# A decoder layer on one core: a negation rewritten, a batch of squares and four transposes moved by one step, four masks moved from VectorE to GpSimd

## The chip, the cores and the metric

The kernel runs on 1 core of one Trainium2 chip. The metric is the device time of one execution in microseconds (us); lower is better. A core has TensorE (PE; its weight loads are listed as PEld), VectorE (DVE), ScalarE (ACT), GpSimd (POOL), SyncE (SP, which issues most DMAs), an SBUF that all of them read and a PSUM of eight banks ("bank" in the rows) that TensorE writes.

## What is computed

One decoder layer for 512 tokens of width 1024: a modulated norm, a token mixer, an output projection, a second norm, and a PEER channel mixer that scores 128 x 128 experts. The mixer has two groups of four heads. The first is causal differential attention with ALiBi, the second a gated DeltaNet in chunks. What matters here, cut from the reference:

```python
# differential attention, per block of 128 queries
p = jax.nn.softmax(s + bias[None, :, None], axis=-1)
pd = p[:, :, 0] - lam * p[:, :, 1]
outs.append(jnp.einsum("bhqk,bkhd->bqhd", pd.astype(v.dtype), vb))
...
# DeltaNet: q and k are l2-normalised; the chunk needs the solution of a unit lower triangular system
kg = l2_norm(qkv[..., G:2 * G].reshape(B, S, GDN_HEADS, GDN_HEAD_DIM))
L = jnp.where(strict, jnp.einsum("bhnid,bhnjd->bhnij", k_beta, k) * decay, 0.0)
rhs = jnp.concatenate([v_beta, k_beta * jnp.exp(g)[..., None]], axis=-1)
sol = lax.linalg.triangular_solve(L, rhs, left_side=True, lower=True, unit_diagonal=True)
```

## The kernel before

Each engine has a stream of its own, written by hand in program order; semaphores join them. An engine works its stream strictly in that order, so one instruction that waits holds up all that is queued behind it on that engine. Weights come as tiles of 128 x 1024 floats. ScalarE rounds a tile to its high part (`hi`, L716), GpSimd subtracts it to get the low part (`lo`, L611), and TensorE multiplies three times (L1129 to L1131, 24 products of 512 columns for a tile).

**Attention and projections run together**, in 18 steps s = 0 to 17 (loops at L836, L1256 and L1813). In step s TensorE multiplies weight tile 10 + s, then makes the scores of unit s (16 units: 4 heads times 4 query blocks), the transposes of unit s-1 (L1205) and the value product of unit s-2 (L1220). VectorE adds the bias and takes two row maxima of unit s (`biased`, L1764), negates them (L1768, 128 x 2 elements), works on the short convolution of a DeltaNet tile (`conv`, L1703 and L1706), and forms the difference of the two softmaxes (`difference`, L1774 to L1779), which the transposes wait for. ScalarE takes the exponentials of unit s (`exps`, L824; they need the negated maxima), copies the transposed unit s-1 (`copy_t`, L834), and in steps 10 and 14 also applies Silu to four DeltaNet tiles (L856) and squares them into `l2r` (L862): K in step 10, Q in step 14. TensorE sums the K squares over partitions ahead of the value product of unit 10 (`SUMS_AT`, L1214, in step 12) with one-column products, and the Q squares in step 16.

**The inverse.** The triangular systems of four tiles t (four heads each, 128 x 512) are inverted by levels, in steps n = 0 to 19 (level n // 4, tile n % 4) and four joining steps. In step n TensorE issues the product P(n) = `LM` times `Tm` (`level_p`, L1337), the product T(n-1) (`level_t`, L1350) and the transposes of step n-2 (`t_transposes`, L1362). ScalarE copies the results to `PM` and `TT`; VectorE subtracts T(n) from `Tm` (`updated`, L1889) and masks `LT` into `LM` for step n+4 (`masked`, L1861). Extra work is hung on some steps by tuples of step numbers: `QK_STEPS` (6 to 9) for the products of Q and K (L1310), which VectorE multiplies by decays (`decayed_qk`, L1855), and `VK_STEPS` (10, 12, 14, 16) for the transposes of V and K of a tile (`vk_transposes`, L1319 and L1321). VectorE scales those three ways (`scaled_vk`, L1881 to L1883). The transposes use the two PSUM banks that the Q-K products used, so the first waits for the last `decayed_qk`, and each later one for the `scaled_vk` before it. At the first VK step VectorE also scales 16 head sums (L1916), and ScalarE rounds weight tile 29 (`hi`).

Before step 0 VectorE makes `LT` of the four tiles in two pairs: `level_factors` (L1839), `first_level` (L1842), `first_inverse` (L1845) and the four first-level masks (L1861). `LM` lies over half of the activations, so the first mask waits until the last projection tile is done (`s_used` at T_OUT). TensorE needs `first_inverse` for its first transposes (L1289) and the mask for P(0) to P(3).

GpSimd, in this stretch, does the `lo` of tiles 10 to 27, one memset (L625), then, when the last Q-K product is out, four products of Q with its decays (L631) and the `lo` of tiles 28 and 29.

After the inverse come the scan over chunks, the output projection, the query projection, and the 256 expert tiles (down L1129 to L1131 in loops, up L1564 to L1568).

Of the kernel before, what the change touches and what calls it, by code (L numbers as in the profile page):

```python
# [98 lines left out]
def build(nc, x, c, mod_tiles, mod_bias_col, gain_cols, in_tiles,  # L99
# [6 lines left out]
    with ExitStack() as ctx:  # L106
        def sem(name):
            return ctx.enter_context(nc.semaphore(name))
# [105 lines left out]
        def mask4(m):  # L214
            return masks[:, m, :].unsqueeze(1).to_broadcast([P, H, P])

        def by_head(ap):
            return ap.rearrange("p (h n) -> p h n", h=H)
# [9 lines left out]

        asm = small[:, 40:52].rearrange("p (s v) -> p s v", s=2)
        rx = small[:, 56:60]  # L230

        G_BETA, G_Y, G_AY, G_SP, G_LNB, G_A, G_DEC, G_BEXP, G_LOG = range(9)
        G_C, G_B = G_Y, G_AY

        QK_STEPS = (6, 7, 8, 9)
        VK_STEPS = (10, 12, 14, 16)
        V_STEPS = (6, 7, 8, 9)
        CONV_STEPS = {10: (2, 3, 4, 5), 11: (5, 6, 7, 8)}
        CROW_STEPS = (1, 4, 5)
# [139 lines left out]
        s_vt = sem("gdn_vk_transposed")  # L379
        s_vtd = sem("gdn_qk_and_vk_scaled")  # L380
        s_lm = sem("inv_masked")
        s_pp = sem("inv_P")
        s_pc = sem("inv_P_copied")
        s_tt = sem("inv_update")
# [205 lines left out]
        def _(pool):  # L590
            g = nc.gpsimd
            g.memset(ident[:], 0.0)
            g.memset(ones[:], 1.0)
            g.memset(small[:, 0:1], EPS)
            g.iota(xij[:, 0, :], pattern=[[0, P]], base=0, channel_multiplier=1)
            g.iota(xij[:, 1, :], pattern=[[1, P]], base=0, channel_multiplier=0)
            g.iota(rel[:], pattern=[[-1, 512]], base=384, channel_multiplier=1,
# [26 lines left out]
            pool.wait_ge(s_sc, H * NB)  # L624
            g.memset(zeros[:], 0.0).then_inc(s_zm, 1)  # L625

            pool.wait_ge(s_kg, 2 * NB)
            pool.wait_ge(s_ce, NB)
            for t in range(NB):
# [76 lines left out]
        def _(act):  # L706
# [129 lines left out]
            for s in range(T_OUT - SLOT0):  # L836
                if s <= H * NB:
                    hi(SLOT0 + s + 2)
                if SLOT0 + s < T_GDN:
                    kq_copy(SLOT0 + s)  # L840
                if s == H * NB:
                    act.wait_ge(s_used, T_OUT - 1)
                    sc.copy(v_copy[10][:], bank[T_OUT % 2][:]).then_inc(s_vc, 1)
                    act.wait_ge(s_oa, SUMS_AT + 1)
                    sc.activation(k_sums, k_sums, ACT.Ln, bias=eps_t).then_inc(s_l2r, 1)
                    act.wait_ge(s_l2, 1)
                    sc.activation(q_sums, bank[2][:, 0:16], ACT.Ln, bias=eps_t).then_inc(s_l2r, 1)
                if s < H * NB:
                    exps(s)
                if 1 <= s <= H * NB:  # L850
                    copy_t(s - 1)
                if s in (10, 14):
                    g = (s - 10) // 4
                    c0 = GDN_ORDER[4 * g]
                    act.wait_ge(s_conv, 4 * g + 4)
                    sc.activation(qkvT[:, c0:c0 + 4, :], qkvT[:, c0:c0 + 4, :],  # L856
                                  ACT.Silu).then_inc(s_silu, 1)
                    if g == 0:
                        act.wait_ge(s_modu, 40)
                    act.wait_ge(s_silu, g + 1)  # L860
                    for n in range(c0, c0 + 4):
                        sc.activation(l2r[:, n, :], qkvT[:, n, :], ACT.Square).then_inc(s_sq, 1)  # L862
# [252 lines left out]
        def _(pe):  # L1115
# [208 lines left out]

            def level_p(n):
                t = n % NB
                pe.wait_ge(s_lm, n + 1)
                if n < NB:
                    pe.wait_ge(s_td, n + 1)
                    if n == 1:  # L1330
                        pe.wait_ge(s_vc, 2)
                else:
                    pe.wait_ge(s_tm, n - NB + 1)
                if n >= 2:
                    pe.wait_ge(s_pc, n - 1)
                for h in range(H):
                    last = mm(bank[t % 2][:, hs(h)], LM[:, t, hs(h)], Tm[:, t, hs(h)], start=True, stop=True)  # L1337
                last.then_inc(s_pp, 1)
# [260 lines left out]
        def _(dve):  # L1599
# [152 lines left out]
            def biased(i):  # L1752
# [12 lines left out]
                                           in1=bias[:, h % 2, 512 - n:512], scale=1.0, scalar=-3e38,  # L1765
                                           op0=ALU.add, op1=ALU.max, accum_out=asm[:, i % 2, m:m + 1])
                v.drain()
                ts(asm[:, i % 2, 2:4], asm[:, i % 2, 0:2], -1.0, None, ALU.mult).then_inc(s_mx, 1)  # L1768

            def difference(i):  # L1770
                n = (i % NB + 1) * P
# [64 lines left out]
            def level_factors(t):  # L1836
                dve.wait_ge(s_kg, t + 1)
                dve.wait_ge(s_de, t + 1)
                tt(LT[:, t, :], E[:, t, :], bank[GRAM_BANK[t]][:], ALU.mult)  # L1839

            def first_level(t):
                tt(by_head(TT[:, t, :]), by_head(LT[:, t, :]), mask4(M_FIRST), ALU.mult)  # L1842
# [13 lines left out]

            def masked(n):
                k, t = divmod(n, NB)
                if k >= 1:
                    dve.wait_ge(s_pp, n - NB + 1)  # L1860
                tt(by_head(LM[:, t, :]), by_head(LT[:, t, :]), mask4(MT + 1 + k), ALU.mult).then_inc(s_lm, 1)  # L1861

            for t0 in (0, 2):
                pair = (t0, t0 + 1)
                for t in pair:
                    level_factors(t)
                v.drain()
                for t in pair:
                    first_level(t)
                v.drain()  # L1870
                for t in pair:
                    first_inverse(t)
                if t0 == 0:
                    dve.wait_ge(s_used, T_OUT)
                for t in pair:
                    masked(t)
            c_args(0)

            def scaled_vk(t):
# [465 lines left out]
```

## Time and profile before

| | |
|---|---|
| time, median of 3 runs | 1721.79 us (1718.48 to 1722.74) |
| the profiled execution | 1721.86 us, of which its span is 1720.1 us |
| busy: TensorE, VectorE | 1681.6 us (98%), 1226.4 us (71%) |
| busy: ScalarE, GpSimd | 694.4 us (40%), 915.1 us (53%) |
| attention with projections (18 steps) | about 87 to 235 us of the span |
| the inverse, to the last join | about 235 to 305 us |
| expert tiles | from about 500 us to the end |

The span is the profiled part of one execution. A busy TensorE is one with a matrix product in flight, and it is nearly always that, so time is to be found in its few idle moments, and in the stretches in which its granted clock is the lower of its two levels, 1.2 instead of 2.4 GHz (in the rows, 1.00 is the full clock, averaged over the stretch). A row of the timeline gives the start, the duration, the engine, the line and the tiles of one instruction or of some equal ones in a row; in brackets stands how long the engine was idle before it and what ended that.

### The profile page before, as it was taken

What the parts mean: (1) busy time and instruction counts of PE and PEld (TensorE: products, weight loads), DVE (VectorE), ACT (ScalarE), POOL (GpSimd) and SP (SyncE); (2) the same over time, 40 slices, a digit from 0 to 9 for tenths busy, and PEclk for the clock granted to TensorE, in tenths of its full rate; (3) what the DMA queues carried; (4) which work ended last, traced back from release to release, by engine and by line L of the source; (5) the groups of instructions that cost most, each with busy time, mean ns of one, the idle gap of its engine ahead of it and who ended that gap; (6) DMA issues with size and microseconds to landing.
All of it is one profiled execution on the core that took longest, in us unless ns stands there. A gap on an engine that the chain in (4) does not pass through costs nothing.

```text
span 1720.1 us, 25791 instructions
## 1 busy us (share of the span) xinstructions
PE 1681.6 (98%) x8004; PEld 1400.6 (81%) x8004; DVE 1226.4 (71%) x3007; ACT 694.4 (40%) x1042; POOL 915.1 (53%) x715
## 2 busy tenths in 40 slices
PE   6999999989999999999999999999999999999998
PEld 5777799878888888888888888888888888888886
DVE  7878767445588798776877642223888888888886
ACT  5453555453342233444444443333333333333333
POOL 0233202222355766667666776664676777767730
PEclk9999999999999999999999999999999999999999
DMA  9832195033236444444444444448999999999994
GB/s 357 315 140 74 50 399 226 33 140 110 86 109 241 147 147 147 147 147 143 143 143 144 143 146 147 143 144 299 351 344 378 354 373 370 359 374 351 387 344 153
DMA packets 149364, 376.22 MB, mean 219 GB/s; under 512 B 32048, under 2 KB 64944, under 8 KB 146096
## 3 DMA queue, kind: packets, MB, share of 16 engines
q1 hardware_dynamic: 114480, 308.04, 50.1%
q0 software_dynamic: 34816, 67.41, 10.9%
q8 instruction: 25, 0.41, 0.1%
q14 instruction: 43, 0.35, 0.1%
HBM read 312.25 MB, written 63.11 MB: 218 GB/s over the span
## 4 chain that ended last, share of the span: by engine, by line
PE 90%; DVE 5%; ACT 2%; DMA 1%; issue 1%; DVEq 1%; SPq 0%; ACTq 0%
PE bank L1129 16%; PE bank L1131 16%; PE bank L1130 16%; PE bank L1564 10%; PE bank L1568 10%; PE bank L1566 10%; PE bank L1350 1%; PE bank L1337 1%; PE bank L1524 1%; DMA g_in<-gate_scratch 1%; DVE modr L1636 1%; DVE small L1768 1%; PE bank L1229 0%; PE bank L1241 0%; PE bank L1220 0%
## 5 line engine op out<-in xcount | busy, mean ns | idle before, releaser
L672 POOL DMA_INDIRECT gate_scratch<-merged,idx_cell x384 | 434.3, 1131 | 210.4 <-issue 108.0
L1129 PE MATMUL bank<-act_hi,whi 128*128 128x512 f32 x1312 | 514.5, 392 | 1.6 <-POOL wlo L611 1.2
L1131 PE MATMUL bank<-act_hi,wlo 128*128 128x512 f32 x1312 | 511.1, 390 | 0.0
L1130 PE MATMUL bank<-act_lo,whi 128*128 128x512 f32 x1312 | 511.0, 390 | 0.0
L2041 DVE TENSOR_TENSOR wlo<-raw,whi 128x1024 fp32r<-128x1024 f32 x247 | 302.0, 1223 | 226.5 <-ACT whi L1037 224.6
L1564 PE MATMUL bank<-whi,chi 128*128 128x512 f32 x768 | 298.8, 389 | 0.8 <-DVE clo L2218 0.8
L1566 PE MATMUL bank<-wlo,chi 128*128 128x512 f32 x768 | 298.8, 389 | 0.0
L1568 PE MATMUL bank<-whi,clo 128*128 128x512 f32 x768 | 298.8, 389 | 0.0
L1129 PEld LDWEIGHTS bank<-act_hi,whi 128*128 128x128 f32 x1312 | 246.9, 188 | 52.6 <-POOL wlo L611 1.3
L1131 PEld LDWEIGHTS bank<-act_hi,wlo 128*128 128x128 f32 x1312 | 246.6, 188 | 51.5
L1130 PEld LDWEIGHTS bank<-act_lo,whi 128*128 128x128 f32 x1312 | 246.8, 188 | 50.0
L690 POOL DMA_INDIRECT rows<-in_expert_tiles,idx_row x128 | 174.8, 1366 | 103.7 <-DVE ysp L2233 78.8
L611 POOL TENSOR_TENSOR wlo<-raw,whi 128x1024 fp32r<-128x1024 f32 x38 | 95.6, 2520 | 245.8 <-ACT whi L716 245.8
L1043 ACT ACTIVATE aout<-bank 128x512 f32<-128x512 f32 x128 | 76.6, 599 | 370.2 <-PE bank L1131 358.5
L1074 ACT CAST chi<-coef 128x384 fp32r<-128x384 f32 x128 | 65.6, 513 | 323.3 <-PE bank L1568 174.6
L681 POOL DMA_INDIRECT asp<-act_scratch,idx_act x128 | 158.2, 1236 | 56.4 <-issue 38.4
L2233 DVE SCALAR_TENSOR_TENSOR ysp<-rows,csp,ysp 128x1024 f32<-128x1024 f32 x127 | 163.3, 1285 | 11.8
L1564 PEld LDWEIGHTS bank<-whi,chi 128*128 128x128 f32 x768 | 144.2, 188 | 31.0 <-issue 1.2
L1568 PEld LDWEIGHTS bank<-whi,clo 128*128 128x128 f32 x768 | 144.2, 188 | 30.0
L1566 PEld LDWEIGHTS bank<-wlo,chi 128*128 128x128 f32 x768 | 144.2, 188 | 29.8
L1037 ACT CAST whi<-raw 128x1024 fp32r<-128x1024 f32 x128 | 133.4, 1043 | 1.0 <-DMA raw<-in_expert_tiles 0.7
L1088 ACT CAST whi<-raw 128x1024 fp32r<-128x1024 f32 x125 | 131.1, 1049 | 0.0
(364 smaller groups left out, 1854.8 us busy)
## 6 DMA issues: line engine op xcount, KB each, us to landing
raw<-in_expert_tiles SPq DMA_DIRECT2D x256, 512.0 KB, 3.7
act_scratch<-aout SPq DMA_DIRECT2D x128, 256.0 KB, 2.2
gate_scratch<-zeros SPq DMA_DIRECT2D x24, 1024.0 KB, 21.8
a_in<-act_scratch SPq DMA_DIRECT2D x128, 192.0 KB, 6.8
g_in<-gate_scratch SPq DMA_DIRECT2D x128, 192.0 KB, 6.5
modr<-in_mod_tiles SPq DMA_DIRECT2D x28, 512.0 KB, 7.9
raw<-in_in_tiles SPq DMA_DIRECT2D x28, 512.0 KB, 6.5
raw<-in_query_tiles SPq DMA_DIRECT2D x16, 512.0 KB, 3.4
```

Of the source, the lines that this page charges most:

```text
L672: g.indirect_dma_start(out=gate_cells, out_offset=bass.IndirectOffsetOnAxis(ap=idx_cell[:, b, k:k + 1], axis=0), in_=merged[:, b, k:k + 1] ...
L681: g.indirect_dma_start(out=asp[:, k:k + 1], out_offset=None, in_=act_cells, in_offset=bass.IndirectOffsetOnAxis(ap=idx_act[:, k:k + 1], ax ...
L690: g.indirect_dma_start(out=rows[:, k % ROWS, :], out_offset=None, in_=expert_rows, in_offset=bass.IndirectOffsetOnAxis(ap=idx_row[:, k:k + ...
L1037: sc.copy(whi4[:, n % WSLOT, :], raw[:, n % RAW, :]).then_inc(s_hi, 1)
L1129: mm(out_bank[:], whi[:, slot, w], act_hi[:, k, :], start=(k == 0), stop=False)
L1130: mm(out_bank[:], whi[:, slot, w], act_lo[:, k, :], start=False, stop=False)
L1131: last = mm(out_bank[:], wlo[:, slot, w], act_hi[:, k, :], start=False, stop=(k == KD - 1))
L1564: mm(o, chi[:, j % WSLOT, a], whi4[:, j % WSLOT, w], start=start, stop=False, skip_group_check=True)
L1566: mm(o, chi[:, j % WSLOT, a], wlo4[:, j % WSLOT, w], start=False, stop=False, skip_group_check=True)
L1568: return mm(o, clo[:, j % WSLOT, a], whi4[:, j % WSLOT, w], start=False, stop=stop, skip_group_check=True)
L2041: tt(wlo4[:, n % WSLOT, :], raw[:, n % RAW, :], whi4[:, n % WSLOT, :].bitcast(F32), ALU.subtract).then_inc(s_lo, 1)
L2233: stt(out=ysp[:], in0=rows[:, k % ROWS, :], scalar=c, in1=ysp[:], op0=ALU.mult, op1=ALU.add).then_inc(s_axpy, 1)
```

## The change

Four edits. (1) The negated maxima are made as zero minus maximum: a two-input subtraction from a pair of zeros (`none2`, filled once at the start by GpSimd) in place of a multiplication by -1. (2) The squares of K move from ScalarE's step 10 to its step 11, behind that step's exponentials and copy; Silu stays in step 10, the squares of Q in step 14. (3) `VK_STEPS` becomes (11, 13, 15, 17); with it move, on VectorE, the scaling L1916 and `scaled_vk`, and on ScalarE the `hi` of tile 29 and the roots of the head sums. (4) The four first-level masks move from VectorE to GpSimd, behind its memset and ahead of the Q products; GpSimd takes over the wait for the last projection tile, and P(0) to P(3) wait for a semaphore of their own.

```diff
+        none2 = small[:, 52:54]
...
-        VK_STEPS = (10, 12, 14, 16)
+        VK_STEPS = (11, 13, 15, 17)
...
+            g.memset(none2, 0.0)
...
             g.memset(zeros[:], 0.0).then_inc(s_zm, 1)
 
+            pool.wait_ge(s_used, T_OUT)
+            for t in range(NB):
+                pool.wait_ge(s_lt, t + 1)
+                g.tensor_tensor(by_head(LM[:, t, :]), by_head(LT[:, t, :]), mask4(MT + 1), ALU.mult
+                                ).then_inc(s_lm0, 1)
...
                     if g == 0:
                         act.wait_ge(s_modu, 40)
+                if s in (11, 14):
+                    g = (s - 11) // 3
+                    c0 = GDN_ORDER[4 * g]
                     act.wait_ge(s_silu, g + 1)
                     for n in range(c0, c0 + 4):
                         sc.activation(l2r[:, n, :], qkvT[:, n, :], ACT.Square).then_inc(s_sq, 1)
...
             def level_p(n):
                 t = n % NB
-                pe.wait_ge(s_lm, n + 1)
                 if n < NB:
+                    pe.wait_ge(s_lm0, n + 1)
                     pe.wait_ge(s_td, n + 1)
                     if n == 1:
                         pe.wait_ge(s_vc, 2)
                 else:
+                    pe.wait_ge(s_lm, n - NB + 1)
                     pe.wait_ge(s_tm, n - NB + 1)
...
-                ts(asm[:, i % 2, 2:4], asm[:, i % 2, 0:2], -1.0, None, ALU.mult).then_inc(s_mx, 1)
+                tt(asm[:, i % 2, 2:4], none2, asm[:, i % 2, 0:2], ALU.subtract).then_inc(s_mx, 1)
...
-                tt(LT[:, t, :], E[:, t, :], bank[GRAM_BANK[t]][:], ALU.mult)
+                tt(LT[:, t, :], E[:, t, :], bank[GRAM_BANK[t]][:], ALU.mult).then_inc(s_lt, 1)
...
-                if k >= 1:
-                    dve.wait_ge(s_pp, n - NB + 1)
+                dve.wait_ge(s_pp, n - NB + 1)
...
-                if t0 == 0:
-                    dve.wait_ge(s_used, T_OUT)
-                for t in pair:
-                    masked(t)
```

ScalarE's stream at steps 10 and 11, before (L856 is Silu, L862 the squares, L716 the `hi` of tile 23, L824 the exponentials, L834 the copy):

```order
L856 ACT_TABLE_LOAD
L856 ACTIVATE qkvT<-qkvT 128x2048 [waits conv_done]
L862 ACTIVATE l2r<-qkvT 128x512 [waits silu_done,mod_used]
L862 ACTIVATE l2r<-qkvT 128x512 x3
L716 CAST whi<-raw 128x1024 [waits split_used,raw_landed3]
L824 ACT_TABLE_LOAD
L824 ACTIVATE pr,small<-pr,small 128x512 [waits attn_max]
L824 ACTIVATE pr,small<-pr,small 128x512
L834 COPY pT<-bank 128x384 [waits attn_values,attn_transposed]
```

and after the change (its lines are numbered anew: L865 Silu, L874 squares, L725 `hi`, L833, L843):

```order
L865 ACT_TABLE_LOAD
L865 ACTIVATE qkvT<-qkvT 128x2048 [waits conv_done]
L725 CAST whi<-raw 128x1024 [waits split_used,raw_landed3,mod_used]
L833 ACT_TABLE_LOAD
L833 ACTIVATE pr,small<-pr,small 128x512 [waits attn_max]
L833 ACTIVATE pr,small<-pr,small 128x512
L843 COPY pT<-bank 128x384 [waits attn_values,attn_transposed]
L874 ACTIVATE l2r<-qkvT 128x512 [waits silu_done]
L874 ACTIVATE l2r<-qkvT 128x512 x3
```

The `hi` of tile 23 now follows Silu directly, and the squares stand behind the copy.

VectorE's stream around the first VK step, before (L1855 is the last `decayed_qk`, L1861 `masked` of steps 13 and 14, L1889 `updated` of steps 10 and 11, L1916 the scaled head sums, L1881 to L1883 `scaled_vk`):

```order
L1855 TENSOR_TENSOR QKT<-QKT,bank 128x512 [waits gdn_grams,q_decays_exp]
L1861 TENSOR_TENSOR LM<-LT,masks 128x512 [waits inv_P]
L1889 TENSOR_TENSOR Tm<-Tm,bank 128x512 [waits inv_update]
L1916 TENSOR_SCALAR gsm<-gsm 128x4x4 [waits attn_head_squares_then_roots]
L1881 TENSOR_TENSOR vbeta<-bank,gsm 128x512 [waits gdn_vk_transposed]
L1882 TENSOR_TENSOR kbeg<-bank,gsm 128x512
L1883 TENSOR_TENSOR kdec<-bank,gsm 128x512
L1861 TENSOR_TENSOR LM<-LT,masks 128x512 [waits inv_P]
L1889 TENSOR_TENSOR Tm<-Tm,bank 128x512 [waits inv_update]
```

and after (L1868, L1873, L1897, L1924, L1889 to L1891 in the same roles):

```order
L1868 TENSOR_TENSOR QKT<-QKT,bank 128x512 [waits gdn_grams,q_decays_exp]
L1873 TENSOR_TENSOR LM<-LT,masks 128x512 [waits inv_P]
L1897 TENSOR_TENSOR Tm<-Tm,bank 128x512 [waits inv_update]
L1873 TENSOR_TENSOR LM<-LT,masks 128x512 [waits inv_P]
L1897 TENSOR_TENSOR Tm<-Tm,bank 128x512 [waits inv_update]
L1924 TENSOR_SCALAR gsm<-gsm 128x4x4 [waits attn_head_squares_then_roots]
L1889 TENSOR_TENSOR vbeta<-bank,gsm 128x512 [waits gdn_vk_transposed]
L1890 TENSOR_TENSOR kbeg<-bank,gsm 128x512
L1891 TENSOR_TENSOR kdec<-bank,gsm 128x512
```

A mask and an update, those of the next step, now stand ahead of the scaled head sums and of `scaled_vk`.

VectorE's stream at the first level, before (L1839 `LT`, L1842 and L1845 the first level and its inverse, L1861 the masks):

```order
L1845 TENSOR_TENSOR TT<-ident,TT 128x512 x2
L1861 TENSOR_TENSOR LM<-LT,masks 128x512 [waits split_used]
L1861 TENSOR_TENSOR LM<-LT,masks 128x512
L1839 TENSOR_TENSOR LT<-vbeta,bank 128x512 [waits gdn_decay_exp,gdn_grams] x2
L1842 TENSOR_TENSOR TT<-LT,masks 128x512 x2
L1845 TENSOR_TENSOR TT<-ident,TT 128x512 x2
```

and GpSimd's after, from its memset to the `lo` of tiles 28 and 29 (L634 are the masks, L640 the Q products):

```order
L629 MEMSET zeros 128x2048 [waits attn_scores]
L634 TENSOR_TENSOR LM<-LT,masks 128x512 [waits inv_L_ready,split_used]
L634 TENSOR_TENSOR LM<-LT,masks 128x512 [waits inv_L_ready] x3
L640 TENSOR_TENSOR qkvT<-qkvT,egT 128x4x128 [waits q_decays_exp,gdn_grams]
L640 TENSOR_TENSOR qkvT<-qkvT,egT 128x4x128 x3
L615 TENSOR_TENSOR wlo<-raw,whi 128x1024 [waits split_hi_ready] x2
```

On VectorE the second pair's `LT` now follows the first pair's inverse with nothing between them; the masks run beside it on GpSimd.

## Rows read from the trace of the kernel before

**Rows 1.** TensorE's waits by line: in total, times, longest.
```profile
PE bank L1205 <- DVE pr L1779: 2.4, 7, 1.2
...
PE bank L1319 <- DVE QKT L1855: 2.3, 1, 2.3
PE bank L1289 <- DVE TT L1845: 2.1, 1, 2.1
```
**Rows 2.** Stretches: busy PE, PEld, DVE, ACT, POOL; PE's clock; DMA share; GB/s.
```profile
180.00:190.00 10.00, 10.00 (x54) 9.38 (x55) 7.24 (x17) 1.35 (x5) 2.01 (x1) 0.66 0.21 73
...
240.00:250.00 10.00, 9.71 (x73) 9.72 (x74) 7.13 (x17) 6.16 (x18) 0.00 (x0) 0.83 1.01 417
270.00:280.00 10.00, 7.58 (x67) 7.14 (x66) 8.39 (x12) 5.72 (x10) 9.44 (x6) 1.00 0.98 397
```
**Rows 3.** Line L1768, the negation: durations in ns (min/median/max), first and last start.
```profile
L1768 DVE TENSOR_SCALAR small<-small x16: 169/1611/2110, 94.1 to 210.7; 128x2 f32<-128x2 f32 x16
```
**Rows 4.** Timeline of GpSimd in the attention steps.
```profile
81.05 8.10 POOL L611 TENSOR_TENSOR wlo<-raw,whi 128x1024 fp32r<-128x1024 f32 x2 [8.51 <-ACT whi L716]
...
175.39 2.40 POOL L611 TENSOR_TENSOR wlo<-raw,whi 128x1024 fp32r<-128x1024 f32 x1 [8.15 <-ACT whi L716]
...
195.12 2.39 POOL L611 TENSOR_TENSOR wlo<-raw,whi 128x1024 fp32r<-128x1024 f32 x1 [13.11 <-ACT whi L716]
```
**Rows 5.** Timeline of VectorE under GpSimd's instructions.
```profile
88.45 0.72 DVE L1728 TENSOR_TENSOR mrow<-mrow 128x1 f32<-128x1 f32 x1 [3.88 <-ACT mrow L811]
...
195.44 2.10 DVE L1768 TENSOR_SCALAR small<-small 128x2 f32<-128x2 f32 x1
```
**Rows 6.** Timeline of ScalarE, steps 10 and 11.
```profile
170.18 1.91 ACT L856 ACTIVATE qkvT<-qkvT 128x2048 f32<-128x2048 f32 x1
172.18 2.19 ACT L862 ACTIVATE l2r<-qkvT 128x512 f32<-128x512 f32 x4
174.28 1.03 ACT L716 CAST whi<-raw 128x1024 fp32r<-128x1024 f32 x1
```
**Rows 7.** Timeline of VectorE, step 11.
```profile
173.22 0.17 DVE L1768 TENSOR_SCALAR small<-small 128x2 f32<-128x2 f32 x1
...
174.11 2.40 DVE L1706 SCALAR_TENSOR_TENSOR qkvT<-bank,mrow,qkvT 128x511 f32<-128x511 f32 x3
178.18 0.17 DVE L1774 RECIPROCAL small<-small 128x2 f32<-128x2 f32 x1 [1.68 <-ACT pr L824]
```
**Rows 8.** Timeline of VectorE at the first level.
```profile
233.21 1.29 DVE L1845 TENSOR_TENSOR TT<-ident,TT 128x512 f32<-128x512 f32 x2
235.61 1.29 DVE L1861 TENSOR_TENSOR LM<-LT,masks 128x512 f32<-128x512 f32 x2 [1.10 <-PE bank L1131]
...
239.54 1.29 DVE L1845 TENSOR_TENSOR TT<-ident,TT 128x512 f32<-128x512 f32 x2
```
**Rows 9.** Timeline of GpSimd in the inverse: a Q product, `lo` of tiles 28, 29.
```profile
268.93 1.29 POOL L631 TENSOR_TENSOR qkvT<-qkvT,egT 128x512 f32<-128x512 f32 x1 [51.92 <-PE bank L1310]
...
274.31 2.81 POOL L611 TENSOR_TENSOR wlo<-raw,whi 128x1024 fp32r<-128x1024 f32 x1
...
277.08 2.35 POOL L611 TENSOR_TENSOR wlo<-raw,whi 128x1024 fp32r<-128x1024 f32 x1
```
**Rows 10.** Timeline of VectorE in the inverse: mask of step 13, scaled head sums.
```profile
273.29 1.61 DVE L1861 TENSOR_TENSOR LM<-LT,masks 128x512 f32<-128x512 f32 x1
...
276.83 0.32 DVE L1916 TENSOR_SCALAR gsm<-gsm 128x16 f32<-128x16 f32 x1
```
**Rows 11.** Timeline of TensorE in the inverse: products P, second V-K transposes.
```profile
237.17 1.06 PE L1337 MATMUL bank<-Tm,LM 128*128 128x128 f32 x8
...
274.24 1.06 PE L1337 MATMUL bank<-Tm,LM 128*128 128x128 f32 x8
...
276.46 1.06 PE L1337 MATMUL bank<-Tm,LM 128*128 128x128 f32 x8
...
279.00 0.66 PE L1319 MATMUL bank<-ident,qkvT 128*128 128x128 f32 x4
```

More of the change, by code:

```diff
@@ L381, in build @@
         s_lm = sem("inv_masked")
+        s_lm0 = sem("inv_first_level_masked")
+        s_lt = sem("inv_L_ready")
         s_pp = sem("inv_P")
```

## The prediction

> **What bounds the kernel now.** TensorE does, almost throughout, so a saving on another engine counts only where TensorE waits for that engine. The list of its waits is the first view to read [rows 1]: the seven waits for the softmax difference (2.4 us, one of them 1.2), one of 2.3 us for the last Q-K product, one of 2.1 us for the first inverse. These, 6.8 us in all, are the places that the four edits touch. The second view is the granted clock by stretches [rows 2]: 0.66 in 180 to 190 us, behind the 1.2 us wait and the one-column K sums; 0.83 in 240 to 250, behind the 2.1 us wait; but 1.00 in 270 to 280, which holds the 2.3 us wait. At half clock the first stretch loses 10 x 0.34 = 3.4 us of TensorE's work and the second 10 x 0.17 = 1.7. The third view is the timeline of VectorE beside GpSimd, which shows what the two do to each other.
>
> **The negation.** Its 16 instances have a median of 1611 ns and a minimum of 169 [rows 3], for two elements a partition. The difference is a hold: the one at 195.44 starts 0.32 us into a `lo` of GpSimd, which ends at 197.51, and itself ends at 197.54 [rows 4, 5]. The new instruction is a subtraction with two SBUF inputs. The trace has one such of 128 x 1: L1728 starts at 88.45 beside a pair of `lo` that ends at 89.15, lasts 0.72 and ends at 89.17 [rows 4, 5]. It was held as well. So is L1861, also with two SBUF inputs, at 273.29: 1.61 us [rows 10] against 0.65 for one of the pair at 235.61 [rows 8]. I take 0 for this edit. Bounds: 0, and -2.4, the seven waits together, if the hold were gone; a loss is excluded, since the place in the stream stays.
>
> The Trainium skill (SBUF — State Buffer, Who interferes with whom) says that a VectorE instruction with two SBUF inputs contends with a GpSimd instruction that reads SBUF, and by that the sum has the same 0; the trace agrees, with 0.72 us at L1728. The Trainium skill's note in Advanced Engine Details and Errata (VectorE Performance Modes) names only VectorE's 2-port modes as blocked by GpSimd; by that the subtraction would go free, which is the first rival below.
>
> **The squares of K.** Before, 2.19 us of squares [rows 6] stand ahead of the `hi` of tile 23 and the exponentials of unit 11; VectorE then idles 1.68 us for these [rows 7] and TensorE 1.2. Now that `hi` starts behind Silu, at about 172.0, and ends at 173.03; GpSimd follows 0.08 us later, as it did before (175.31 to 175.39 [rows 4, 6]), so at 173.11. VectorE's negation of unit 11 starts at 173.22 [rows 7]. It was free there, because GpSimd's `lo` came late; now `lo` is first by 0.1 us and holds it to 175.5. Convolution follows, from the end of the negation at 173.39 to 176.51 before [rows 7], 3.12 us, so now to 178.6. Then the reciprocal starts at 178.6 where it started at 178.18. The exponentials are no limit: from the end of `hi` (175.31) to their end (178.18) they took 2.9 us with a table load, so from 175.5 at most to 178.4. **+0.4 us.** The squares end some 2.6 us after the exponentials at the latest, beside the difference and the transposes. Bounds: -1.2 (VectorE first at 173.2) and +0.4; what a shorter wait gives back in clock is in rival 2.
>
> **The first-level masks.** Before, VectorE ends the first pair's inverse at 234.50, waits 1.10 us for the last tile and does two masks; the second pair's first inverse is done at about 240.2 [rows 8], for which TensorE waits 2.1. Now the second pair starts at 234.4 and has its `LT` (one input in PSUM) by 235.7. But L1842 and L1845 read two SBUF tiles, and GpSimd's masks read SBUF from 235.6 on, 1.29 us each, as the Q products take [rows 9]. Mask one to 236.9, in time for P(0), which started at 237.17 [rows 11]; the two L1842 to 238.1; in the drain behind them GpSimd gets in, to 239.4; the first inverse to 240.0. **-0.2 us.** Bounds: -2.1 with no hold; +1.0 if GpSimd gets in between any two of VectorE's instructions, when the first inverse is done at 241.2 (236.9, then twice 0.65 and 1.29, then 0.65, with handoffs). If VectorE gets all turns, P(1) waits for the second mask until 240.6, and nothing is won either. The 3.2 us of masks that VectorE is rid of count nowhere else: it idles soon after.
>
> **The V-K transposes.** Before, TensorE waits 2.3 us for the last Q-K product [rows 1]. Now it does one more step of the inverse first, 2.22 us (274.24 to 276.46 [rows 11]), which fits into that wait, and starts the first transposes when it did before. Up to here 2.2 us is won. Then what was ahead of the second transposes moves too. The second transposes need `scaled_vk` of tile 0, behind which VectorE's stream has now a mask and an update more. The mask of step 13 ends at 274.90, held by GpSimd's Q products [rows 10]. The update of step 10 follows, and the mask of step 14, new in this place, starts at 275.6: GpSimd's `lo` of tile 28 reads until 277.12 [rows 9], so it ends at 277.7. Behind it, GpSimd's `lo` of tile 29 starts, 2.35 us [rows 9], to 280.05. (Its `hi` is a step later on ScalarE, but still at 273.6, before GpSimd is free.) VectorE's update of step 11 ends at 278.3, and then come the scaled head sums, L1916, which GpSimd holds: they started at 276.83 beside the `lo` of tile 28 and ended at 277.15, 0.03 behind it [rows 9, 10]. So they end at 280.1. From their end to the second transposes it was 279.00 - 277.15 = 1.85 us [rows 10, 11], so these start at 281.95. TensorE, which leaves the first transposes at 274.24 as before, has two steps to do and is ready at 278.7. It waits 3.25 us where it waited 0.3. Net 2.95 - 2.22 = **+0.7 us**. The third and fourth transposes have no `lo` beside them and go as before. Bounds: -2.2 with no new wait; +1.0 if `lo` of tile 29 gets in ahead of the mask.
>
> **The clock behind that wait.** A wait of 3.25 us is longer than both in this stage that were over 2 us, of which one was followed by the lower clock and one was not [rows 2]. Bounds 0 and 3.4 (as in 180 to 190); I take half of the 1.7: **+0.85**.
>
> The fill of `none2` at the start is one more short instruction on GpSimd, whose first `lo` is that of tile 10; I take 0, between 0 and 0.2 (L1768's shortest, for as many elements).
>
> **The sum**: 0 + 0.4 - 0.2 + 0.7 + 0.85 = +1.8 us. The profiled execution took 1721.86 us, 0.07 above the median of the runs, so I predict 1723.7 us. About 0.3%, 5.2 us, is what a measurement of this kernel can tell from no change; the bounds are 1716.6 and 1727.0.
>
> **Rivals.**
> 1. *VectorE's two-input instructions go free.* Then the waits for the difference go (-2.4), that for the first inverse (-2.1), and at the V-K transposes the mask of step 14 isn't held, L1916 falls beside the `lo` of tile 28 as before, and -2.1 stays: 1715.3 us. Against it: L1728 and L1861 above. 0.1.
> 2. *VectorE's negation is first at 173.2.* A tenth of a us decides it. Then the 1.2 us wait goes, 1.6 less than the forecast: 1722.1; with half of the low-clock loss behind it given back (1.7), 1720.4. For it: the margin is thin. Against: both chains start from the same `lo`, so the order should hold from run to run. 0.17.
> 3. *L1916 comes in ahead of the `lo` of tile 29.* Then `scaled_vk` starts at 278.5, the second transposes at 280.3; the wait is 1.6, net 1.3 - 2.2 = -0.9, without a clock loss: 1721.2. For it: 0.6 us at 277.1 to 277.7 decide. Against: `lo` was queued behind its predecessor with nothing between them. 0.13.
> 4. *GpSimd's reads hold VectorE at every turn, and TensorE loses its clock for long.* First inverse +1.0, squares +0.4, transposes +0.7, and behind the 3.25 us wait a stretch as in 180 to 190, +3.4: +5.5, 1727.4 us, slower. It decides where the first inverse comes after 241 and the clock of 280 to 290 is below 0.7. For it: that stretch followed a wait of only 1.2. Against: behind 2.1 us it was half as much. 0.1.
>
> **How the numbers follow.** The forecast has 0.5. Cases 2 and 3 together would give 1717.9. The range 1717.5 to 1727.0 holds all but rival 1 and the upper half of rival 4, about 0.85, less what runs differ among themselves. Faster by over 0.3%: rival 1 and a little of 2 with 3, 0.12. Slower: rival 4, 0.1. The rest, 0.78, is within 0.3%.
>
> **What would show it.** The negation's median stays near 1.6 us (right) or falls below 0.3 (rival 1). In step 11 it is near 2.3 us, and TensorE's longest wait for the difference is about 1.65 (right) or that wait is gone (rival 2). TensorE waits about 2 us at the first transposes of the second pair, next to nothing at the first V-K transposes, and about 3.25 at the second, behind scaled head sums of nearly 2 us; a short L1916 there is rival 3. The prediction is wrong if the transposes' waits go without a new one, or if a place away from these four gains or loses over 2 us.

## The result, and the profile after

| | before | changed |
|---|---|---|
| median of 22 runs each | 1720.89 us (1718.40 to 1726.73) | 1725.16 us (1721.70 to 1726.54) |
| ratio, 95% interval | | 1.0018 [1.0011, 1.0025] |
| the profiled execution, its span | 1721.86, 1720.1 us | 1723.52, 1721.7 us |

By the ratio this is about 3.1 us more (0.0018 x 1720.89; by the interval 1.9 to 4.3), where 1.8 was forecast: inside the range, and within 0.3%. The two medians lie 4.3 us apart, at the upper end of that interval; the text goes by the ratio. The profiled execution shows only 1.6 us; why is seen below.

TensorE's waits by line in the profile of the changed kernel (in total, times, longest), which answer to [rows 1]:

```profile
PE bank L1331 <- DVE kdec L1891: 2.8, 1, 2.8
PE bank L1217 <- DVE pr L1792: 2.7, 7, 1.6
PE bank L1301 <- DVE TT L1858: 2.6, 1, 2.6
```

The wait of 2.3 us for the last Q-K product is gone, and one of 2.8 us for the scaled V and K of tile 0 has come. The other two have grown, from 2.4 to 2.7 and from 2.1 to 2.6.

The negation's line in the same profile (durations in ns: min/median/max), for [rows 3]:

```profile
L1781 DVE TENSOR_TENSOR small<-small x16: 161/1608/2294, 94.2 to 212.8; 128x2 f32<-128x2 f32 x16
```

The median went from 1611 to 1608 ns: the subtraction is held as the multiplication was.

The timeline of the changed kernel at the three other places (start, duration, engine, line), for [rows 4, 7], [rows 8] and [rows 9 to 11]:

```profile
173.18 2.39 POOL L615 TENSOR_TENSOR wlo<-raw,whi 128x1024 fp32r<-128x1024 f32 x1 [5.85 <-ACT whi L725]
173.29 2.29 DVE L1781 TENSOR_TENSOR small<-small 128x2 f32<-128x2 f32 x1
180.30 0.66 PE L1217 MATMUL bank<-ident,pr 128*128 128x128 f32 x4 [1.55 <-DVE pr L1792]
...
236.10 6.29 POOL L634 TENSOR_TENSOR LM<-LT,masks 128x512 f32<-128x512 f32 x4 [17.01 <-PE bank L1143]
236.25 3.34 DVE L1855 TENSOR_TENSOR TT<-LT,masks 128x512 f32<-128x512 f32 x2
239.66 3.27 DVE L1858 TENSOR_TENSOR TT<-ident,TT 128x512 f32<-128x512 f32 x2
241.31 0.66 PE L1301 MATMUL bank<-ident,TT 128*128 128x128 f32 x4 [2.64 <-DVE TT L1858]
...
274.07 5.57 POOL L615 TENSOR_TENSOR wlo<-raw,whi 128x1024 fp32r<-128x1024 f32 x2
275.35 2.08 DVE L1873 TENSOR_TENSOR LM<-LT,masks 128x512 f32<-128x512 f32 x1
277.95 1.72 DVE L1924 TENSOR_SCALAR gsm<-gsm 128x16 f32<-128x16 f32 x1
281.51 1.11 PE L1331 MATMUL bank<-ident,qkvT 128*128 128x128 f32 x4 [2.77 <-DVE kdec L1891]
283.27 1.68 PE L1350 MATMUL bank<-Tm,LM 128*128 128x128 f32 x8
```

In step 11 `lo` starts 0.11 us ahead of the negation, which ends 0.01 behind it. At the first level VectorE's four instructions, 1.29 us a pair before, take 3.34 and 3.27 us, as long as the four masks stand beside them. At the V-K transposes the mask of step 14 and the head sums end with the first and the second `lo`. Behind that wait four transposes take 1.11 us instead of 0.66 and a product P 1.68 instead of 1.06 [rows 11]: the lower clock.

Taken singly, the second mask and VectorE's second instruction at the first level are these:

```profile
237.33 1.71 POOL L634 TENSOR_TENSOR LM<-LT,masks 128x512 f32<-128x512 f32 x1
237.84 1.75 DVE L1855 TENSOR_TENSOR TT<-LT,masks 128x512 f32<-128x512 f32 x1
```

The mask starts first, and VectorE's instruction ends 0.55 us behind it (239.59 and 239.04), a little less than the 0.65 us that it takes without a neighbour.

Stretches of the changed kernel (columns as in [rows 2]):

```profile
180.00:190.00 10.00, 9.70 (x50) 9.41 (x51) 7.10 (x18) 1.88 (x6) 2.65 (x1) 0.61 0.16 52
240.00:250.00 10.00, 8.56 (x75) 8.37 (x76) 8.29 (x15) 6.42 (x18) 2.38 (x2) 1.00 1.01 415
270.00:280.00 10.00, 8.71 (x76) 8.14 (x74) 9.72 (x10) 6.39 (x11) 9.64 (x5) 1.00 1.03 414
280.00:290.00 10.00, 8.49 (x62) 8.34 (x63) 7.37 (x13) 2.74 (x5) 0.00 (x0) 0.83 0.37 137
```

A new low stretch stands at 280, and that of 240 is missing in this execution, as is one at 220 to 230 (0.83 before, 1.00 here). Where such a stretch falls differs from execution to execution. To keep this apart from the edits, every profile of this study is cut at the same four starts on VectorE: the first row maxima, the first `LT`, the first update and the first join. Before:

```profile
93.52 0.29 DVE L1764 CUSTOM_DVE_ANT_0 pr<-bank,bias 128x128 f32<-128x128 f32 x1
...
230.19 0.69 DVE L1839 TENSOR_TENSOR LT<-vbeta,bank 128x512 f32<-128x512 f32 x1 [2.71 <-PE bank L1252]
...
244.84 0.69 DVE L1889 TENSOR_TENSOR Tm<-Tm,bank 128x512 f32<-128x512 f32 x1 [1.76 <-PE bank L1350]
...
301.06 0.42 DVE L1893 TENSOR_SCALAR TT<-bank 64x256 f32<-64x256 f32 x1 [0.96 <-PE bank L1382]
```

and changed:

```profile
93.59 0.29 DVE L1777 CUSTOM_DVE_ANT_0 pr<-bank,bias 128x128 f32<-128x128 f32 x1
...
230.63 0.69 DVE L1852 TENSOR_TENSOR LT<-vbeta,bank 128x512 f32<-128x512 f32 x1 [2.46 <-PE bank L1264]
...
244.58 0.69 DVE L1897 TENSOR_TENSOR Tm<-Tm,bank 128x512 f32<-128x512 f32 x1 [0.60 <-PE bank L1363]
...
302.81 0.41 DVE L1901 TENSOR_SCALAR TT<-bank 64x256 f32<-64x256 f32 x1 [0.96 <-PE bank L1395]
```

Stage A (attention) is the first difference, B (first level) the second, C (inverse with the V-K transposes) the third. In us, with the ratio to the kernel before on the same chip:

| kernel | A | B | C | ratio [95%] |
|---|---|---|---|---|
| before | 136.67 | 14.65 | 56.22 | |
| changed | 137.04 | 13.95 | 58.23 | 1.0018 [1.0011, 1.0025] |
| changed, once more | 138.75 | 15.21 | 58.15 | 1.0023 [1.0013, 1.0032] |
| third edit alone | 136.76 | 14.65 | 58.32 | 1.0005 [0.9991, 1.0018] |
| fourth alone | 136.70 | 13.95 | 58.52 | 1.0005 [0.9991, 1.0018] |
| second alone | 135.50 | 13.02 | 56.21 | 1.0007 [0.9992, 1.0021] |
| first alone | 136.65 | 14.65 | 56.22 | 1.0004 [0.9990, 1.0018] |
| changed, late `lo` | 135.42 | 13.95 | 53.84 | 0.9985 [0.9973, 0.9997] |
| no negation, second edit | 130.97 | 13.02 | 56.22 | 0.9991 [0.9979, 1.0003] |
| reordered masks | 138.33 | 11.83 | 58.54 | 0.9997 [0.9986, 1.0008] |
| all without holds | 135.87 | 11.82 | 53.86 | 0.9961 [0.9948, 0.9973] |
| changed, third undone | 137.09 | 14.99 | 58.52 | 1.0020 [1.0009, 1.0031] |
| third and late `lo` | 136.74 | 14.65 | 53.85 | 0.9989 [0.9980, 0.9998] |
| all without holds, but masks on GpSimd | 135.84 | 15.08 | 53.85 | 0.9968 [0.9958, 0.9979] |

Two executions that fall alike in the clock agree in a stage to 0.1 us or so, while the ratio of one edit is uncertain by more than 2 us: the stages tell the edits apart, the ratios only the sums. B has two values for the same code, by whether 240 to 250 us is at 0.83 (before 14.65, with the second edit alone 13.02).

The differences within A are mostly such stretches too. An estimate takes off from A what the low clock cost in each stretch between 90 and 230 us, 10 us times what its granted clock lacks to 1.00 (before: 3.4 in 180 to 190 and 1.7 in 220 to 230). What is left is 131.4 to 131.7 us in the six profiles with the old place of the squares, 131.9 to 132.1 in the five with the new place and a negation, and 129.0 to 129.3 in the three without a negation. So the moved squares cost about 0.4 us, and leaving out the negation wins 2.6 to 3.1, whatever the clock does beside it.

### The profile page after: what moved, and what is told of

It reads as the page before. It is cut to its first block, busy times and chain, and to the rows that moved or that the text cites. A ratio compares the mean times of both kernels' runs of the same rounds, so it can differ in the third digit from the quotient of the medians.

```text
span 1721.7 us, 25792 instructions
## 1 busy us (share of the span) xinstructions
PE 1684.1 (98%) x8004; PEld 1402.2 (81%) x8004; DVE 1231.0 (71%) x3003; ACT 694.4 (40%) x1042; POOL 922.2 (54%) x720
## 4 chain that ended last, share of the span: by engine, by line
PE 89%; DVE 6%; DMA 1%; ACT 1%; DVEq 1%; issue 1%; SPq 0%; ACTq 0%
PE bank L1141 16%; PE bank L1143 16%; PE bank L1142 16%; PE bank L1577 10%; PE bank L1579 10%; PE bank L1581 10%; PE bank L1363 1%; PE bank L1537 1%; DMA g_in<-gate_scratch 1%; PE bank L1350 1%; DVE qkvT L1719 1%; DVE modr L1649 1%; DVE small L1781 1%; PE bank L1241 1%; PE bank L1232 0%
```

## The experiments

**Each edit alone.** On the kernel before:

```diff
-        VK_STEPS = (10, 12, 14, 16)
+        VK_STEPS = (11, 13, 15, 17)
```

> The kernel before with the third edit alone (V and K tiles one step of the inverse later). Theory A (each edit carries its own small part, and the third the largest): the wait for the first V-K transposes (2.3 us) goes and one of 2.5 to 3.3 us for the second ones comes, behind a mask of step 14 and scaled head sums that GpSimd's differences of tiles 28 and 29 hold to about 2 us each; against the kernel before +0.3 to +0.8 us from the waits and 0 to 1.7 from a stretch of low clock behind the new one, so 1721.2 to 1723.4, ratio 1.0002 to 1.0015. Theory B (the edits cost nothing by themselves, the executions differ by where the clock falls): ratio 1.0000 within its interval, and the low stretches lie elsewhere than in 280 to 290 us. Theory C (the third edit gains its 2.2 us and another edit loses more): ratio 0.9987, no wait over 1 us at the second transposes.

TensorE's wait, and the stretch behind it:

```profile
PE bank L1319 <- DVE kdec L1883: 2.8, 1, 2.8
```
```profile
280.00:290.00 10.00, 8.39 (x61) 8.24 (x62) 7.30 (x12) 2.84 (x6) 0.00 (x0) 0.83 0.19 64
```

The ratio says little, C says it: 58.32 against 56.22, 2.1 us, where the changed kernel loses 2.0, with the same wait and the same clock. That is theory A for this edit, with more lost to the clock than to the wait.

The fourth edit alone is its lines of the diff.

```diff
+            pool.wait_ge(s_used, T_OUT)
+            for t in range(NB):
+                pool.wait_ge(s_lt, t + 1)
+                g.tensor_tensor(by_head(LM[:, t, :]), by_head(LT[:, t, :]), mask4(MT + 1), ALU.mult
...
-                for t in pair:
-                    masked(t)
```

> The kernel before with the fourth edit alone (first-level masks on GpSimd). Theory A: four masks back to back on GpSimd, and between any two of them one VectorE instruction of the second pair's first level, which is held to about 1.65 us each; the first inverse of tile 2 is done 0.5 to 0.7 us later than in the kernel before and TensorE's wait for it is 2.6 us instead of 2.1; ratio 1.0002 to 1.0005, less where the low clock of 240 to 250 us stays away (then down to 0.9995). Theory B: ratio 1.0000, the wait for the first inverse as before, 2.1 us. Theory C (this is the edit that carries the whole loss): ratio 1.0015 or more.

The pairs took 3.34 and 3.27 us and the wait was 2.6 us, as theory A has it. B is 13.95 where the second edit alone, at the same clock, has 13.02: +0.93 us. Of this 0.58 is the longer wait (2.64 instead of 2.06); most of the rest is a second wait, of 0.28, for the first inverse of tile 3. What no theory expected is C, 58.52 (see the run with the third edit undone).

```diff
+                if s in (11, 14):
+                    g = (s - 11) // 3
+                    c0 = GDN_ORDER[4 * g]
                     act.wait_ge(s_silu, g + 1)
```

> The kernel before with the second edit alone (squares of K a step later). Theory A: VectorE's negation of unit 11 is held behind GpSimd's difference, to 2.3 us as in the changed kernel, the wait of the transposes of unit 11 is 1.55 us instead of 1.2, and these start 0.4 us later; the lower clock of 180 to 190 us lasts into 190 to 200, worth up to 1.7 us more; ratio 1.0002 to 1.0012. Theory B: the negation of unit 11 is held too, but the clock behind it is as in the kernel before; ratio 1.0002. Theory C: this edit carries the whole loss, ratio 1.0018.

The timeline in step 11:

```profile
174.07 2.40 POOL L611 TENSOR_TENSOR wlo<-raw,whi 128x1024 fp32r<-128x1024 f32 x1 [5.87 <-ACT whi L716]
...
174.17 2.32 DVE L1771 TENSOR_SCALAR small<-small 128x2 f32<-128x2 f32 x1
```

The hold is that of the changed kernel, with the old form of the negation; the longest wait is 1.6 us. The clock was 0.73 in 180 to 190 and 0.93 in 190 to 200, against 0.66 and 1.00: by the estimate above 3.4 us lost in either profile, so theory B is nearer than A. A is even shorter than before, because 220 to 230 us is at full clock here. Such stretches spread A from 135.4 to 138.8 us where the negation stands, and hide the 0.35 in the plain times.

```diff
-                ts(asm[:, i % 2, 2:4], asm[:, i % 2, 0:2], -1.0, None, ALU.mult).then_inc(s_mx, 1)
+                tt(asm[:, i % 2, 2:4], none2, asm[:, i % 2, 0:2], ALU.subtract).then_inc(s_mx, 1)
```

> The kernel before with the first edit alone (negation as a subtraction from zero). Theory A: the new instruction is held as the old one was, median 1.6 us of 16, all waits of TensorE as before; ratio 1.0000 with an interval that holds 1. Theory C (two inputs in SBUF make the hold longer, or the form is slower): the median is 1.8 us or more, the waits for the softmax difference grow to 2.6 us or more, ratio 1.0005 or more. A median under 0.3 us would overthrow both.

```profile
L1770 DVE TENSOR_TENSOR small<-small x16: 160/1606/2118, 93.8 to 210.5; 128x2 f32<-128x2 f32 x16
```

A, B and C agree with before to 0.02 us, and the seven waits are 2.4 us: the edit does nothing.

**The hold at the V-K transposes.** The changed kernel with one more wait on GpSimd:

```diff
+            pool.wait_ge(s_ona, NB)
             for n in range(T_OUT, T_OUT + 2):
                 lo(n, n)
```

> The changed kernel, with GpSimd's differences of tiles 28 and 29 behind one more wait: for the scaled head sums of the attention, at about 309 us instead of 274. Theory A (the wait at the second V-K transposes comes from the mask of step 14 and the head sums, held by these two differences): the mask takes about 0.7 us and the head sums about 0.2, TensorE's waits for the V-K transposes fall from 2.8 us to under 0.8, the granted clock of 280 to 290 us is 1.00; 2.0 to 4.3 us less than the changed kernel, so 0.9993 to 1.0006 of the kernel before. Theory B (VectorE has too much ahead of the scaling of V and K by itself, without GpSimd): a wait of 2 us or more stays, ratio 1.0015 or more. Theory C (the two differences only move the trouble): a new wait of TensorE of over 1 us between 309 and 345 us, ratio 1.001 or more.

```profile
273.64 0.69 DVE L1874 TENSOR_TENSOR LM<-LT,masks 128x512 f32<-128x512 f32 x1
...
274.85 0.17 DVE L1925 TENSOR_SCALAR gsm<-gsm 128x16 f32<-128x16 f32 x1
...
303.14 4.68 POOL L615 TENSOR_TENSOR wlo<-raw,whi 128x1024 fp32r<-128x1024 f32 x2 [30.74 <-DVE onat L1937]
```

The mask takes 0.69 us instead of 2.08 and the head sums 0.17 instead of 1.72; no wait for the V-K transposes is left in the list, 280 to 290 us is at 1.00, and C is 53.84, 4.4 us less than in the changed kernel. The two `lo` cost nothing where they are now: from the first join to the output projection all fourteen profiles take 29.91 or 29.92 us. That is theory A; the ratio, 0.9985, came out below its range.

The same wait, with the third edit alone:

> The kernel before with the third edit alone and the differences of tiles 28 and 29 behind the scaled head sums. Theory A (the later step wins its 2.2 us as soon as GpSimd leaves the mask of step 14 and the head sums alone): both waits at the V-K transposes are under 0.8 us, 2.0 to 2.5 us less than the kernel before, ratio 0.9980 to 0.9995. Theory B (what is won comes back as a wait later on): a wait of over 1.5 us between 280 and 345 us, ratio 0.9997 to 1.0010.

```profile
280.15 0.66 PE L1320 MATMUL bank<-ident,qkvT 128*128 128x128 f32 x4
```

The second transposes wait for nothing. C is 53.85: 2.4 us under before. The third edit does win its step. With the two `lo` at their old time it cost 4.5 us more than here (58.32), its win and nearly as much again.

**No negation.** The kernel before with the second edit, and:

```diff
-                dst, scale = (qaT, QK ** -0.5) if (n - T_KQ) % 2 else (kaT, 1.0)
+                dst, scale = (qaT, -QK ** -0.5) if (n - T_KQ) % 2 else (kaT, 1.0)
...
-                                         bias=asm[:, i % 2, 2 + m:3 + m],
+                                         bias=asm[:, i % 2, m:m + 1], scale=-1.0,
...
-                                           op0=ALU.add, op1=ALU.max, accum_out=asm[:, i % 2, m:m + 1])
-                v.drain()
-                ts(asm[:, i % 2, 2:4], asm[:, i % 2, 0:2], -1.0, None, ALU.mult).then_inc(s_mx, 1)
+                                                  op0=ALU.add, op1=ALU.min, accum_out=asm[:, i % 2, m:m + 1])
+                last.then_inc(s_mx, 1)
```

> The kernel before with the second edit and without any negation: Q is scaled by the negative factor and the bias has its sign turned, so that VectorE makes minima of negated scores, and the exponential takes scale -1 and the minimum as its bias. Theory A (the hold of the negation by GpSimd is what TensorE waits for at the softmax differences): the seven waits, 2.4 us, are under 0.4 us in all, the transposes of unit 11 wait for nothing, and the lower clock of 180 to 200 us may stay away, worth up to 3.4 us; ratio 0.9966 to 0.9990. Theory B (the negation was beside the path, the exponentials or the convolution set the end): the waits stay over 1.5 us, ratio 0.9995 to 1.0005.

```profile
PE bank L1208 <- DVE pr L1781: 0.2, 1, 0.2
```

The seven waits are one of 0.2 us: theory A by the waits, while the ratio, 0.9991, lies just above its range and its interval holds 1. What it is worth in an execution depends on the clock: A is 130.97 here, with 180 to 190 us at 0.83 and the rest of the stage full, but 135.87 and 135.84 in the two other kernels without a negation, where 180 to 190 us is at 0.66 and 210 to 230 us is low too. The low stretch at 180 us is thus there without any wait. In the kernel with all holds removed it follows TensorE's one-column sums of the K squares:

```profile
178.08 4.51 PE L1233 MATMUL bank<-ones,l2r 128*128 128x1 f32 x32
...
180.00:190.00 10.00, 10.00 (x43) 8.74 (x43) 2.25 (x8) 0.00 (x0) 0.44 (x1) 0.66 0.14 52
```

**The first level in another order.** All masks on VectorE:

```diff
...
+            for t in (2, 3):
+                level_factors(t)
+            v.drain()
+            dve.wait_ge(s_used, T_OUT)
+            masked(0)
+            for t in (2, 3):
+                first_level(t)
+            v.drain()
+            masked(1)
+            for t in (2, 3):
+                first_inverse(t)
+            for t in (2, 3):
+                masked(t)
```

> The kernel before, all masks on VectorE, but in another order: the gram products of tiles 2 and 3 ahead of the wait for the last tile, then the mask of tile 0, the first level of tiles 2 and 3, the mask of tile 1, the first inverses of tiles 2 and 3, and their masks. Theory A (what the fourth edit had to win was the VectorE time ahead of the second pair's first inverse, and GpSimd's reads took it back): each of these instructions takes about 0.65 us, the first inverse of tile 2 is done 1.0 to 1.4 us sooner than in the kernel before, the wait of 2.1 us falls to 0.7 to 1.1; ratio 0.9986 to 0.9995. Theory B (the second pair's gram products or their exponentials set the end): the wait stays about 2.1 us, ratio 1.0000.

```profile
PE bank L1289 <- DVE TT L1845: 0.9, 1, 0.9
```

The wait is 0.9, B 11.83: 1.2 us under the 13.02 of the old order, 2.1 under GpSimd's masks. That is theory A by the wait, but C is 58.54 again, and the ratio is 0.9997, above its range, with an interval that holds 1.

**All without holds.** Second and third edit, no negation, late `lo`, reordered masks:

> The second and third edits, no negation as in the run without one, the reordered masks on VectorE instead of the fourth edit, and the differences of tiles 28 and 29 late. Theory A (the edits win what their waits promised, as soon as no instruction of VectorE on the path stands beside a read of GpSimd): waits of 2.4, 1.2 and 2.2 us go, 5.8 us in all, with up to 1.7 us more or less from the clock; 0.9955 to 0.9977 of the kernel before. Theory B (what is won is given back at the next wait, or by a lower clock): ratio 0.9985 to 1.0005.

The time is 1714.94 us (median of 5 runs), the ratio 0.9961: faster than both kernels, as theory A has it. Of the three long waits, only 0.9 us at the first inverse is left:

```profile
PE bank L1293 <- DVE TT L1848: 0.9, 1, 0.9
```

With GpSimd's masks in the place of the reordered ones:

> The best version so far with the fourth edit (first-level masks on GpSimd) in the place of the reordered masks on VectorE. Theory A (GpSimd gets in between any two instructions of VectorE that read two SBUF tiles): the wait at the first inverse is 2.4 to 2.7 us instead of 0.9, 1.5 to 1.9 us more than with the reordered masks, 0.9967 to 0.9984 of the kernel before. Theory B (GpSimd's masks are as good as the reordered ones): 0.9955 to 0.9966 and a wait of 1 us.

```profile
PE bank L1300 <- DVE TT L1856: 2.6, 1, 2.6
```

The wait is back at 2.6 us, as theory A has it. B is 15.08 against 11.82; by the estimate above 1.7 us of this is clock (0.96 in 230 to 240 and 0.87 in 240 to 250), which leaves 1.6. The intervals of the ratios, 0.9968 and 0.9961, overlap, so the times alone don't show it.

**The changed kernel again, and without its third edit.** The first has no edit:

> The changed kernel once more, beside fresh runs of the kernel before. Theory A (the wait of 2.8 us at the second V-K transposes is followed by a stretch of low clock in every execution, and costs more than its own length): ratio 1.0008 to 1.0022, the wait is there again, 280 to 290 us is granted less than 0.9, and the best execution is 2 us or more above the best of the kernel before. Theory B (the ratio of 1.0018 was mostly the luck of where the clock falls): ratio 1.0000 to 1.0006, 280 to 290 us at full clock.

The ratio is 1.0023, just above theory A's range, the wait 2.8 us, 280 to 290 us at 0.83, and the best execution 4.0 us above the best before (1722.57 and 1718.53): theory A. That the low clock follows in every execution is more than was seen, since one execution of a kernel is profiled; it did in all three profiles with this wait.

```diff
-        VK_STEPS = (11, 13, 15, 17)
+        VK_STEPS = (10, 12, 14, 16)
```

> The changed kernel with its third edit undone (V and K tiles at their old steps). Theory A (the third edit carries the larger part of the loss): the wait of 2.3 us for the last Q-K product is back, that at the second transposes is under 1 us, and the ratio to the kernel before falls to 1.0002 to 1.0010 (0.4 us of the squares and 0.5 of the masks stay, and the clock). Theory C (squares and masks carry it): the ratio stays at 1.0015 or more.

**This one missed.** The ratio stayed at 1.0020, which is theory C's number. TensorE at the old steps:

```profile
273.88 0.63 PE L1331 MATMUL bank<-ident,qkvT 128*128 128x128 f32 x4 [2.27 <-DVE QKT L1868]
...
274.83 1.92 PE L1350 MATMUL bank<-Tm,LM 128*128 128x128 f32 x8
276.54 1.83 PE L1363 MATMUL bank<-PM,TT 128*128 128x128 f32 x8
...
281.85 0.66 PE L1331 MATMUL bank<-ident,qkvT 128*128 128x128 f32 x4 [0.82 <-DVE kdec L1891]
```

The wait of 2.27 us is that of before, but here the lower clock follows it: two products of 1.06 us take 1.92 and 1.83. The head sums are then late enough to meet the `lo` of tile 29, and 0.82 us are waited once more. C is 58.52, no better than the 58.2 with the third edit. The low clock followed the first wait in all three profiles with the old V-K steps and a changed first level (fourth alone, reordered, this one), and in none of the four with the old first level (before, second alone, first alone, no negation), with the same wait of 2.3 us in all seven. Whether the first level decides this, or seven profiles are too few, stays open. The third and the fourth edit do not add up here: either one alone brings C to 58.3 or 58.5, and both together to 58.2.

## Why the prediction held, and where it was off

**The negation, 0: right**, and so is its reason. The first rival (two-input instructions go free) is out: the median stayed at 1.6 us. The Trainium skill (SBUF — State Buffer, Who interferes with whom) has a VectorE instruction with two SBUF inputs contend with a GpSimd instruction that reads SBUF; the trace agrees, with 2.08 us for the mask of step 14 beside a `lo` and 0.69 without one. The fill of `none2`, also taken as 0, shows in no stage of the run with the first edit alone; GpSimd's first `lo` is that of tile 8, not of tile 10.

**The squares, +0.4: right.** `lo` was first by the tenth of a us that the second rival turned on, 0.10 to 0.12 us in all five profiles with this edit and a negation, so this was not luck; TensorE's longest wait went from 1.2 to 1.55 us, +0.35.

**The first-level masks, -0.2: wrong**, at the step that lets GpSimd in only "in the drain behind them". VectorE never had two turns in a row: a waiting GpSimd instruction came in between any two (masks start at 236.10, 237.33, 239.00 and 240.67 us), which was the case of the bound of +1.0. It measured +0.93 at the full clock, and +0.34 to +0.56 (14.99 and 15.21 against 14.65) where 240 to 250 us is low and TensorE is too slow to wait a second time. The four masks that VectorE is rid of are 2.6 us by [rows 8], not 3.2; nothing hangs on it.

**The V-K transposes, +0.7: mechanism right, wait somewhat smaller.** TensorE waits 2.77 us instead of the 3.25 forecast, and waited 2.27 before: +0.5. The third rival (head sums ahead of the second `lo`) was not seen.

**The clock, +0.85: too small.** The forecast took half of 1.7 us, because one of the two waits before had been followed by the low clock; behind this wait it came in all three profiles. Two groups of transposes and a product P take 3.28 us behind the wait (281.51 to 284.79, the start of the next product), and 1.83 at the third transposes of the same profile (288.42 to 290.25): 1.45 us. Rival 4 took the stretch of 180 to 190 us for one that followed the wait of 1.2 us; it was no guide, since it is low without that wait as well.

**The sum** by these is 0 + 0.35 + 0.3 to 0.9 + 0.5 + 1.45 = 2.6 to 3.2 us against +1.8, and the ratio gives 3.1. Two terms were too small and one too large; that the time fell inside the range owes something to the range, 9.5 us wide. The sum says where the changed kernel loses against the kernel before, not what undoing one edit gives back: without the third edit the ratio stays at 1.0020. Rival 4 was half right: VectorE was held at every turn, but the clock of 280 to 290 us was 0.83, not below 0.7. The profiled pair showed 1.6 us because before had the low stretches of 220 and 240 and the changed kernel did not: B is 0.7 shorter there in spite of its longer wait. By the estimate above the low clock took 6.8 us from each of the two, so that their 1.6 us are the waits in the main. In the second profile of the changed kernel B is 0.56 longer and the span 3.8 us longer than before.

## What to carry to other kernels

Before a step is moved, look at what the neighbour on the shared SBUF reads does at the new time: here moving two instructions of GpSimd by 30 us turned +2.1 us into -2.4 for the same edit (58.32 and 53.85 in C against 56.22). A wait of TensorE of 2 to 3 us can cost its length and some 1.5 us more in clock, so count both. Where single edits are worth less than the spread of the runs, compare the start times of the same instructions stage by stage.

## What was not expected of the hardware

- VectorE and GpSimd, both with instructions queued that read two SBUF tiles, take turns one by one: four instructions of 0.65 us beside four masks took 6.6 us in place of 2.6 in all six profiles with them.
- The lower clock is a matter of more than the wait: the same 2.27 us was followed by it in three profiles and not in four, that of 2.8 us in three of three, and at 180 us it came without a wait behind the one-column sums.
- From the first join to the end of the span all fourteen profiles take 1418.9 to 1419.2 us: what they differ by comes from the first 300 us.
